# A two-layer hybrid encoder on eight cores: the end of the program written anew

## The chip, the cores and the metric

The kernel runs on all 8 cores of one Trainium2 chip. Each core runs the same program on its own share of the data and exchanges nothing with the others. The time is the device time of the slowest core in microseconds (us); the figure is the median of several executions. A profile was taken of one execution on its slowest core, core 1. Engines: PE is TensorE, DVE is VectorE, ACT is ScalarE, POOL is GpSimd, SP is SyncE, which here only issues DMAs.

## What is computed

The reference runs a prompt (4 streams of 4096 positions) and a sample (8 streams of 16 new positions) through two layers, the A layer (causal conv, RG-LRU recurrence) and then the B layer:

```python
def b_layer(x, k, v):
    q, gate = b_queries(x, b_norm, b_w_in, q_norm)   # 16 heads of 64, 2 KV heads
    o = swa(q, k, v, sinks)                          # softmax with a learned sink and ALiBi
    return x + (o * silu(gate)) @ b_w_out

def sink_softmax(s, sink):
    m = maximum(max(s), sink)
    p = exp(s - m)
    return p / (sum(p) + exp(sink - m))
```

A query of the prompt sees its own chunk of 64 keys and the two chunks before it. The sample's 16 queries see 128 cached keys and their own 16.

## The kernel before

Each core has half of one prompt stream and one sample stream. The A layer runs first, channels on the partitions. The B layer then works on `NV` = 18 tiles of 128 positions: tile 0 gives keys and values only, tiles 1 to 16 are full prompt tiles, and tile 17 is the sample tile, of which 16 rows are real (`NS` = 16). Every tile, the sample's too, is treated as 128 rows.

The B layer is a software pipeline written out by hand. Each engine has a function (`sp`, `pe`, `act`, `dve`, `pool`), and in each a function `iteration(i)` works on three tiles: the front of tile `f = i` (projections of queries, gates, keys and values), the attention of tile `a = i - 2`, and the output projection of tile `o = i - 3`. Each engine executes its instructions in the order in which they stand, and semaphores tie the engines together. Iterations 3 to 20 stand behind the A layer. Iteration 17 has the last front, that of the sample tile. Three iterations follow without a front: 18 (attention of tile 16, output of tile 15), 19 (attention of the sample tile, output of 16), and 20 (output of the sample tile).

The attention of a tile goes in four steps `st` of four heads each. PE multiplies keys with turned queries into the PSUM tile PS, 128 x 1024 (L469, four matmuls). ACT takes the exponential of it into PX (L711; the profile calls this tile PE). POOL multiplies that with the ALiBi decay and mask, EAB, into PTT as bf16 (L1143). PE multiplies PTT with the values and a column of ones into the PSUM tile PV (L482, L484, eight matmuls). DVE adds the sink to the sums (L926), takes the reciprocal (L928), scales the values by it into TMPO (L929) and multiplies that with the gate SGB into OG (L932). One PS tile serves all steps, so the scores of step `st` wait for the exponential of step `st - 1` (`s_exp`). One PV tile does too, so values wait until DVE has read the ones before (`s_den`). PTT and PX have two buffers each.

When OG of a tile is complete (`s_og`), SP turns it with a DMA transpose into OGT (L354). PE multiplies OGT with WoutB into P1 in two halves of eight matmuls (`out_proj`, L502), and DVE adds each half to the residual X1 (`resid`, L936). SP stores X1 (L386). P1 holds the gate projection of the next tile before: ACT works it into SGB with Exp, Ln and Exp (L720 to L722), DVE multiplies SGB with P1 (L940, `s_sgb`), and `out_proj` waits for that. DVE's first attention step of a tile waits until the transpose of the OG before has landed (`s_ogt`), since OG has one buffer.

Of the kernel before, what the change touches and what calls it, by code (L numbers as in the profile page):

```python
# [71 lines left out]
def build(seq=SEQ):  # L72
# [120 lines left out]
    def v3(t, n=128):  # L193
        return t[:, :].rearrange("p (c t) -> p c t", c=NCH)[:, :, 0:n]
# [65 lines left out]
    def sp():  # L260
        e = nc.sync
# [126 lines left out]
        for s in range(NSTEP):  # L388
# [39 lines left out]
        e.wait_ge(s_cstd, 32)
# [4 lines left out]
    def pe():  # L433
# [201 lines left out]
                iteration(IT_PE[s])  # L635
        e.wait_ge(s_x1, 36)
        e.wait_ge(s_sg, GF)
        for i in range(3, NV + 3):
            iteration(i)

    def act():
        e = nc.scalar
# [668 lines left out]
```

## Time and profile before

| | us |
|---|---|
| three executions | 774.49, 771.94, 776.37; median 774.49 |
| the profiled execution: device time | 774.54 |
| the profiled execution: span of core 1 | 773.5 |
| spans of the 8 cores | 764.5 to 773.5 |
| PE, DVE, ACT, POOL busy | 602.3, 602.6, 541.7, 457.0 |

Busy tenths of the page over 40 equal slices of 19.3 us each; PEclk is the granted TensorE clock in tenths, where 9 is 90% or more:

```profile
PE   2564556676587799999987797789999989999664
DVE  3575999999999999999988554278778867888743
ACT  3587969797888878887876545276777677766520
POOL 1233879686878767767665631356555555565461
PEclk9996977879889999999999799899999999999977
```

The last two slices, from 734.8 us on, hold most of the three iterations without a front. A row of a timeline below gives the start, the duration, the engine, the line of the kernel, the operation and the tiles (written <- read) and, in brackets, the idle time before it with what ended it. A group of equal instructions in a row shows one duration over all of them.

### The profile page before, as it was taken

The page shows a single profiled execution, that of the slowest core. Times are in us where ns is not written, and L with a number is a line of the kernel's source. Part 1 is how long each engine was busy: PE and PEld are TensorE (multiplying, and loading weights), DVE is VectorE, ACT ScalarE, POOL GpSimd, SP SyncE. Part 2 cuts the span into 40 slices and gives each one's busy share as a digit, 9 for nine tenths or more (in the row PEclk, how much of TensorE's full clock was granted, in tenths as well). Part 3 has the DMA queues.
Part 4 walks back from the last instruction along what each step waited for, and adds up shares of the span by engine and source line. Part 5 has one row for each costly group of instructions (what it writes and reads, how often), then busy time and mean ns, then how long its engine had stood idle before and what let it go on. Part 6 is the DMA issues. An engine that isn't in the chain of part 4 may idle for free.

```text
span 773.5 us, 13220 instructions; the slowest of 8 cores (764.5 to 773.5 us)
## 1 busy us (share of the span) xinstructions
PE 602.3 (78%) x3509; PEld 298.7 (39%) x3509; DVE 602.6 (78%) x1191; ACT 541.7 (70%) x818; POOL 457.0 (59%) x449
## 2 busy tenths in 40 slices
PE   2564556676587799999987797789999989999664
PEld 0231223333244345555544443244444444444321
DVE  3575999999999999999988554278778867888743
ACT  3587969797888878887876545276777677766520
POOL 1233879686878767767665631356555555565461
PEclk9996977879889999999999799899999999999977
DMA  7973746576573607262613356854575556743321
GB/s 147 202 156 108 184 75 180 115 169 126 132 178 73 174 32 215 81 181 82 193 56 111 92 193 117 174 96 111 136 144 108 128 119 137 114 107 92 85 54 44
DMA packets 119617, 97.08 MB, mean 126 GB/s; under 512 B 97920, under 2 KB 99736, under 8 KB 119545
## 3 DMA queue, kind: packets, MB, share of 16 engines
q1 hardware_dynamic: 114361, 86.80, 44.5%
q0 software_dynamic: 5184, 9.44, 8.0%
q8 instruction: 31, 0.51, 0.3%
q14 instruction: 41, 0.34, 0.2%
HBM read 64.28 MB, written 18.19 MB: 107 GB/s over the span
## 4 chain that ended last, share of the span: by engine, by line
issue 23%; ACT 22%; PE 20%; DVE 19%; DMA 7%; POOL 7%; SPq 1%; DVEq 1%; ACTq 0%; POOLq 0%
PE P L495 5%; PE PW L602 4%; DVE TI L1014 4%; DMA XS<-xt 4%; PE P L502 3%; ACT A L804 3%; DVE TI L1035 2%; POOL PTT L1143 2%; ACT TI L774 2%; PE XP L571 2%; ACT XNK L654 2%; DVE SS L950 2%; DVE XNK L860 2%; ACT PE L711 2%; PE PG L585 2%
## 5 line engine op out<-in xcount | busy, mean ns | idle before, releaser
L1143 POOL TENSOR_TENSOR PTT<-PE,EAB 128x1024 bf16<-128x1024 f32 x68 | 147.8, 2182 | 116.6 <-ACT PE L711 107.3
L1014 DVE SCALAR_TENSOR_TENSOR TI<-XP,PVT,TI 128x384 f32<-128x384 f32 (+1 forms) x264 | 152.5, 596 | 23.6 <-ACT TI L774 21.8
L571 PE MATMUL XP<-XNT,WinX 128*128 128x387 bf16 (+1 forms) x704 | 150.3, 365 | 14.6 <-DMA XNT<-XNK 10.5
L711 ACT ACTIVATE PE<-PS,MNEG 128x1024 f32<-128x1024 f32 x68 | 75.3, 1108 | 79.3 <-PE PS L469 77.9
L1035 DVE TENSOR_TENSOR_SCAN TI<-LA,HC,TI 128x384 f32<-128x384 f32 (+1 forms) x88 | 101.2, 1150 | 12.1 <-POOL TI L1184 11.5
L1184 POOL TENSOR_TENSOR TI<-A,TI 128x384 f32<-128x384 f32 (+1 forms) x88 | 96.6, 1097 | 15.0 <-ACT A L804 14.9
L571 PEld LDWEIGHTS XP<-XNT,WinX 128*128 128x128 bf16 x704 | 75.2, 108 | 75.9 <-issue 41.5
L617 PE MATMUL GR<-XCb,WG 128*128 128x384 bf16 (+1 forms) x176 | 46.1, 347 | 72.5 <-POOL XCb L1159 36.6
L1174 POOL TENSOR_TENSOR A<-LA 128x384 f32<-128x384 f32 (+1 forms) x88 | 90.9, 1033 | 0.0
L1159 POOL CAST XCb<-TI 128x384 bf16<-128x384 f32 (+1 forms) x88 | 47.8, 543 | 63.0 <-DVE TI L1014 62.6
L1167 POOL TENSOR_TENSOR HG<-TI,SG 128x384 bf16<-128x384 f32 (+1 forms) x48 | 46.4, 966 | 63.8 <-DVE TI L1035 47.3
L774 ACT ACTIVATE TI<-XP,PVT 128x384 f32<-128x384 f32 (+1 forms) x88 | 58.5, 666 | 33.6 <-PE XP L571 18.5
L602 PE MATMUL PW<-WoutA,HG 128*128 128x512 bf16 (+1 forms) x264 | 65.5, 393 | 19.5 <-POOL HG L1167 12.0
L495 PE MATMUL P<-WinB,XNK 128*128 128x512 bf16 x320 | 78.1, 394 | 2.4 <-DVE X L936 1.1
L502 PE MATMUL P<-WoutB,OGT 128*128 128x512 bf16 x272 | 67.0, 403 | 6.4 <-DMA OGT<-OG 6.2
L585 PE MATMUL PG<-XNT,WinG 128*128 128x384 bf16 (+1 forms) x384 | 70.5, 329 | 0.0
L791 ACT ACTIVATE GR<-GR,BAH 128x384 f32<-128x384 f32 (+1 forms) x88 | 48.6, 552 | 26.9 <-PE GR L617 26.3
L797 ACT ACTIVATE LA<-GR,CH 128x384 f32<-128x384 f32 (+1 forms) x88 | 59.4, 675 | 5.8 <-DVE TI L1035 5.8
L932 DVE TENSOR_TENSOR OG<-TMPO,SGB 128x256 bf16<-128x256 f32 x68 | 56.9, 837 | 2.3
L940 DVE TENSOR_TENSOR SGB<-SGB,P 128x1024 f32<-128x1024 f32 x17 | 20.7, 1220 | 48.0 <-ACT SGB L722 48.0
L617 PEld LDWEIGHTS GR<-XCb,WG 128*128 128x128 bf16 x176 | 15.5, 102 | 98.7 <-issue 90.6
L585 PEld LDWEIGHTS PG<-XNT,WinG 128*128 128x128 bf16 x384 | 38.4, 101 | 25.2 <-issue 3.6
(154 smaller groups left out, 1113.6 us busy)
## 6 DMA issues: line engine op xcount, KB each, us to landing
XS<-xt SPq DMA_DIRECT2D x32, 512.0 KB, 5.3
x1d<-XR SPq DMA_DIRECT2D x18, 512.0 KB, 2.9
XR<-xt SPq DMA_DIRECT2D x17, 512.0 KB, 3.8
BST<-w_in_b SPq DMA_DIRECT2D x16, 512.0 KB, 6.2
XS<-x1d SPq DMA_DIRECT2D x9, 512.0 KB, 4.1
X<-x1d SPq DMA_DIRECT2D x9, 512.0 KB, 4.0
yp<-XS SPq DMA_DIRECT2D x8, 512.0 KB, 3.0
yp<-X SPq DMA_DIRECT2D x8, 512.0 KB, 3.0
```

The costliest lines, as they stand in the source:

```text
L495: ins = e.matmul(P[:, half * 512:(half + 1) * 512], xcol(kc), WinB[:, kc, c0 + half * 512:c0 + (half + 1) * 512], start=(kc == 0), stop=(k ...
L502: ins = e.matmul(P1[:, half * 512:(half + 1) * 512], v3(OGT)[:, kc, :], WoutB[:, kc, half * 512:(half + 1) * 512], start=(kc == 0), stop=( ...
L571: ins = e.matmul(XP[s % NXP][:, 0:n + 3], WinX[:, c, kc, :], XNT[k % 2][:, kc, X0 - 3:X0 + n], start=(kc == 0), stop=(kc == NCH - 1))
L585: ins = e.matmul(PG[j % 2][:, 0:n], WinG[:, cj, kc, :], XNT[kj % 2][:, kc, X0:X0 + n], start=(kc == 0), stop=(kc == NCH - 1))
L602: ins = e.matmul(out_bank(w)[0:n, :], HG[:, (8 * (kt - FULL0) + kc) % NHG, off:off + n], WoutA[:, kc, f * 512:(f + 1) * 512], start=(kc == ...
L711: e.activation(PX[st % 2][:, :], PS[:, :], AF.Exp, bias=MNEG[:, 0:1])._wait_ge(s_sc, g + 1).then_inc(s_exp, 1)
L774: e.activation(TI[:, s % NTI, 0:n], XP[s % NXP][:, 0:n], AF.Identity, bias=PVT[:, 32 + c:33 + c], scale=PVT[:, c:c + 1])._wait_ge(s_x, s + ...
L1014: e.scalar_tensor_tensor(TI[:, s % NTI, 0:n], XP[s % NXP][:, t:t + n], PVT[:, 8 * t + c:8 * t + c + 1], TI[:, s % NTI, 0:n], ALU.mult, ALU ...
L1035: ins = e.tensor_tensor_scan(t[:, 0:n], l[:, 0:n], t[:, 0:n], HC[:, cj:cj + 1], ALU.mult, ALU.add)
L1143: e.tensor_tensor(PTT[st % 2][:, :], PX[st % 2][:, :], EAB[:, st].rearrange("p r a j q -> p (r a j q)"), ALU.mult)._wait_ge(s_exp, g + 1). ...
L1174: e.tensor_tensor(A2[:, j % NA2, 0:n], LA[:, j % NLA, 0:n], LA[:, j % NLA, 0:n], ALU.mult)._wait_ge(s_ea, j + 1).then_inc(s_a2, 1)
L1184: e.tensor_tensor(TI[:, j % NTI, 0:n], A2[:, j % NA2, 0:n], TI[:, j % NTI, 0:n], ALU.mult)._wait_ge(s_ti, j + 1).then_inc(s_b, 1)
```

## The change

Nothing is changed up to iteration 17. Iterations 18 to 20 are replaced by straight code on each engine (POOL keeps iteration 18). In it A is tile 16 and S the sample tile, 17.

- Tile A's scores use two PSUM tiles in turn, PS for steps 0 and 2, P0 for steps 1 and 3. Its values use PV for steps 0 and 2 and PM for steps 1 and 3. PE's order is new: three steps of scores may stand before the first values, and the output projection of tile 15 stands behind values 1.
- The Exp of the gate stands between ACT's exponentials of steps 1 and 2; its Ln and Exp stand between steps 2 and 3. DVE multiplies SGB with P1 behind the attention steps 0 and 1, and adds the residual of tile 15 behind step 2.
- The sample tile's attention uses its 16 queries only: 8 score matmuls of 64 columns, one exponential over 512 columns, four POOL multiplications of 128 columns each, 32 matmuls of values with 16 columns of weights, and four DVE steps on 16 partitions. The values of its four steps go into the two banks of P0, into PV and into PM.
- The sample tile's gated output is written to OGS, a buffer of its own, and turned by a DMA transpose of 16 rows into OGTS. Its output projection goes into P0 and stands right behind that of tile A, which goes into P1.
- SP issues the store of tile 15 behind the turn of tile A.

```diff
@@ sp() @@
-        for i in range(3, NV + 3):
+        for i in range(3, NV):
             iteration(i)
...
+        turn_og(A - 1)
+        e.wait_ge(s_sc, 4 * (S - NAH + 1))
+        e.wait_ge(s_kd, S + 1)
+        e.dma_start_transpose(out=K2[:, S % NAH], in_=KD[:, :, :].rearrange("p k t -> p (k t)")).then_inc(s_k2t[S % NAH], 16)
+        e.wait_ge(s_qn, S)
+        e.dma_start_transpose(out=v3(QNT[S % 3]), in_=QN[:, :]).then_inc(s_qnt[S % 3], 16)
...
+        turn_og(A)
+        store_y(A - 1)
+        e.wait_ge(s_og, 4 * S)
...
+        e.dma_start_transpose(out=v3(OGTS)[:, :, 0:NS], in_=OGS[0:NS, :]).then_inc(s_ogts, 16)
+        store_y(A)
+        store_y(S)
@@ pe() @@
+        def scores(st):
+            kvh = st // 2
+            P = PS if st % 2 == 0 else P0
+            if st >= 2:
+                e.wait_ge(s_exp, 4 * (A - 1) + st - 1)
+            elif st == 0:
+                e.wait_ge(s_exp, 4 * (A - 1))
...
+        def values(st):
+            kvh = st // 2
+            g = 4 * (A - 1) + st
+            P = PV if st % 2 == 0 else PM
+            e.wait_ge(s_pt, g + 1)
...
+            else:
+                e.wait_ge(s_den, 3 * (g - 1))
...
+        def out_proj(P, T, n, half):
+            for kc in range(NCH):
+                ins = e.matmul(P[0:n, half * 512:(half + 1) * 512], v3(T)[:, kc, 0:n],
+                               WoutB[:, kc, half * 512:(half + 1) * 512], start=(kc == 0), stop=(kc == NCH - 1))
+            ins.then_inc(s_wob, 1)
...
+        scores(0)
+        e.wait_ge(s_qn, S)
+        e.wait_ge(s_qsq, S)
+        scores(1)
+        scores(2)
+        values(0)
+        scores(3)
+        values(1)
+        e.wait_ge(s_ogt, 16 * (A - 1))
+        e.wait_ge(s_sgb, S)
+        out_proj(P1, OGT, 128, 0)
+        out_proj(P1, OGT, 128, 1)
+        values(2)
...
+        for kvh in range(2):
+            for blk, Kt in ((0, K2sp), (1, K2s)):
+                for par in range(2):
+                    c0 = par * 512 + blk * 128 + kvh * 64
+                    ins = e.matmul(PS[:, c0:c0 + 64], Kt[64 * par:64 * par + 64, kvh, :],
+                                   v3(QNT[S % 3])[64 * par:64 * par + 64, 4 * kvh:4 * kvh + 4, 0:NS], start=True, stop=True)
+        ins.then_inc(s_sc, 1)
+        values(3)
+        e.wait_ge(s_pt, 4 * (S - 1) + 1)
...
+        for t, P in ((0, P0[:, 0:512]), (1, P0[:, 512:D]), (2, PV), (3, PM)):
+            if t >= 2:
+                e.wait_ge(s_den, 3 * (4 * (S - 1) + t - 3))
+            for jj in range(4):
+                c0 = (jj % 2) * 256 + (2 * t + jj // 2) * NS
+                e.matmul(P[0:NS, jj * 65:(jj + 1) * 65], PTT[0][:, c0:c0 + NS], VAsp[:, t // 2, :],
+                         start=True, stop=False)
...
+        e.wait_ge(s_ogt, 16 * A)
...
+        out_proj(P1, OGT, 128, 0)
...
+        out_proj(P1, OGT, 128, 1)
+        e.wait_ge(s_ogts, 16)
...
+        out_proj(P0, OGTS, NS, 0)
+        out_proj(P0, OGTS, NS, 1)
@@ act() @@
+        def expo(st):
+            g = 4 * (A - 1) + st
+            e.wait_ge(s_pt, g - 1)
+            P = PS if st % 2 == 0 else P0
+            e.activation(PX[st % 2][:, :], P[:, :], AF.Exp, bias=MNEG[:, 0:1])._wait_ge(s_sc, g + 1).then_inc(s_exp, 1)
+
+        expo(0)
+        expo(1)
...
+        e.activation(T[:, :], P1[:, :], AF.Exp, scale=-1.0)._wait_ge(s_gbb, S).then_inc(s_eg, 1)
+        expo(2)
+        e.activation(T[:, :], T[:, :], AF.Ln, bias=CONSTS[:, 3:4])._wait_ge(s_eg, S).then_inc(s_lg, 1)
+        e.activation(T[:, :], T[:, :], AF.Exp, scale=-1.0)._wait_ge(s_lg, S).then_inc(s_sig, 1)
+        expo(3)
+        e.wait_ge(s_pt, 4 * (A - 1) + 3)
+        e.activation(PX[0][:, 0:512].rearrange("p (r c) -> p r c", r=2), PS[:, :].rearrange("p (r c) -> p r c", r=2)[:, :, 0:256],
+                     AF.Exp, bias=MNEG[:, 0:1])._wait_ge(s_sc, 4 * (S - 1) + 1).then_inc(s_exp, 1)
@@ dve() @@
+        e.wait_ge(s_sgb, A)
+        e.wait_ge(s_ogt, 16 * (A - 1))
+        attn(PV, SGB[A % 3], OG, 128, 4 * (A - 1), 0)
+        attn(PM, SGB[A % 3], OG, 128, 4 * (A - 1) + 1, 1)
+        e.tensor_tensor(SGB[S % 3][:, :], SGB[S % 3][:, :], P1[:, :], ALU.mult)._wait_ge(s_sig, S).then_inc(s_sgb, 1)
+        attn(PV, SGB[A % 3], OG, 128, 4 * (A - 1) + 2, 2)
+        resid(A - 1, P1, 128, 0)
+        resid(A - 1, P1, 128, 1)
+        attn(PM, SGB[A % 3], OG, 128, 4 * (A - 1) + 3, 3)
...
+        attn(P0, SGB[S % 3], OGS, NS, 4 * (S - 1), 0)
+        attn(P0[:, 512:D], SGB[S % 3], OGS, NS, 4 * (S - 1) + 1, 1)
+        attn(PV, SGB[S % 3], OGS, NS, 4 * (S - 1) + 2, 2)
+        attn(PM, SGB[S % 3], OGS, NS, 4 * (S - 1) + 3, 3)
+        resid(A, P1, 128, 0)
+        resid(A, P1, 128, 1)
+        resid(S, P0, NS, 0)
+        resid(S, P0, NS, 1)
@@ pool() @@
-        for i in range(3, NV + 3):
+        for i in range(3, NV + 1):
             iteration(i)
+        e.wait_ge(s_pvm, 4 * (NV - 3) + 3)
+        e.wait_ge(s_exp, 4 * (NV - 2) + 1)
+        for par in range(2):
+            for blk in range(2):
+                c0 = par * 256 + blk * 128
+                ins = e.tensor_tensor(PTT[0][:, c0:c0 + 128].rearrange("p (s j q) -> p s j q", s=4, j=2),
+                                      PX[0][:, c0:c0 + 128].rearrange("p (s j q) -> p s j q", s=4, j=2),
+                                      EAB[:, :, par, blk, :, 0:NS], ALU.mult)
+        ins.then_inc(s_pt, 1)
```

`attn(P, G, OGx, n, g, st)` is DVE's attention step of before with its PSUM tile, gate, output and number of partitions as arguments, and `resid(o, P, n, h)` likewise.

## Rows read from the trace of the kernel before

**Rows 1.** span and mean granted TensorE clock of each core
```profile
core 1: 773.5 us, clock 0.920
...
core 5: 772.3 us, clock 0.918
```

**Rows 2.** chain of waits on core 1, 715 to 774 us, shares by line
```profile
by line: PE P L502 27.4%; issue 18.5%; POOL PTT L1143 17.3%; DMA OGT<-OG 10.6%; DVE OG L932 4.9%; ACT PE L711 3.7%; DVE TMPO L929 3.0%; PE PV L482 2.6%; DVE SS L950 2.3%; PE PS L469 2.0%; PE PV L484 1.6%; DVE SMO L928 1.3%; DVE SMO L926 1.2
```

**Rows 3.** timeline of PE, core 1: start, duration, instruction, count, [idle <-releaser]
```profile
719.15 3.61 PE L502 MATMUL P<-WoutB,OGT 128*128 128x512 bf16 x16 [1.29 <-DMA OGT<-OG]
...
728.68 0.39 PE L469 MATMUL PS<-QNT,K 64*128 64x256 bf16 x4 [0.16 <-issue]
...
734.55 0.61 PE L469 MATMUL PS<-QNT,K 64*128 64x256 bf16 x4 [1.02 <-ACT PE L711]
735.10 5.51 PE L502 MATMUL P<-WoutB,OGT 128*128 128x512 bf16 x16
...
750.39 4.69 PE L502 MATMUL P<-WoutB,OGT 128*128 128x512 bf16 x16
...
764.65 6.07 PE L502 MATMUL P<-WoutB,OGT 128*128 128x512 bf16 x16 [4.88 <-DMA OGT<-OG]
```

**Rows 4.** the same timeline for ACT
```profile
729.11 1.11 ACT L711 ACTIVATE PE<-PS,MNEG 128x1024 f32<-128x1024 f32 x1 [4.14 <-PE PS L469]
730.12 1.01 ACT L720 ACTIVATE SGB<-P 128x1024 f32<-128x1024 f32 x1
731.17 1.15 ACT L721 ACTIVATE SGB<-SGB,CONSTS 128x1024 f32<-128x1024 f32 x1
732.35 1.06 ACT L722 ACTIVATE SGB<-SGB 128x1024 f32<-128x1024 f32 x1
```

**Rows 5.** the same timeline for POOL
```profile
730.30 2.28 POOL L1143 TENSOR_TENSOR PTT<-PE,EAB 128x1024 bf16<-128x1024 f32 x1 [2.84 <-ACT PE L711]
734.49 4.38 POOL L1143 TENSOR_TENSOR PTT<-PE,EAB 128x1024 bf16<-128x1024 f32 x2 [1.91 <-ACT PE L711]
742.41 2.12 POOL L1143 TENSOR_TENSOR PTT<-PE,EAB 128x1024 bf16<-128x1024 f32 x1 [3.54 <-PE PV L484]
```

**Rows 6.** the same timeline for DVE
```profile
733.44 1.22 DVE L940 TENSOR_TENSOR SGB<-SGB,P 128x1024 f32<-128x1024 f32 x1 [2.84 <-ACT SGB L722]
...
735.43 1.46 DVE L932 TENSOR_TENSOR OG<-TMPO,SGB 128x256 bf16<-128x256 f32 x1
...
740.96 0.16 DVE L926 TENSOR_TENSOR SMO<-PV,SINKE 128x4 f32<-128x4 f32 x1 [1.54 <-PE PV L484]
...
742.16 0.68 DVE L936 TENSOR_TENSOR X<-X,P 128x512 f32<-128x512 f32 x1
742.76 0.15 DVE L926 TENSOR_TENSOR SMO<-PV,SINKE 128x4 f32<-128x4 f32 x1
...
743.62 1.19 DVE L932 TENSOR_TENSOR OG<-TMPO,SGB 128x256 bf16<-128x256 f32 x1
...
760.74 0.42 DVE L932 TENSOR_TENSOR OG<-TMPO,SGB 128x256 bf16<-128x256 f32 x1
...
770.76 0.69 DVE L936 TENSOR_TENSOR X<-X,P 128x512 f32<-128x512 f32 x1 [1.82 <-PE P L502]
```

**Rows 7.** the same timeline for SP, which issues the DMAs
```profile
730.73 1.22 SPq L354 DMA_TRANSPOSE OGT<-OG  x1
...
761.32 1.24 SPq L354 DMA_TRANSPOSE OGT<-OG  x1
```

**Rows 8.** core 1, a stretch: PE, PEld, DVE, ACT, POOL busy; clock; DMA
```profile
766.00:768.00 2.00, 2.00 (x6) 0.62 (x5) 0.00 (x0) 0.00 (x0) 0.00 (x0) 0.50 0.00 0
```

**Rows 9.** DMA issues, 700 to 774 us: engine, op, count, us to landing
```profile
K<-KD SPq DMA_TRANSPOSE x3, 2.3
```

**Rows 10.** groups by shape, core 1: count, busy us, mean ns, idle before
```profile
L1174 POOL TENSOR_TENSOR A<-LA 128x288 f32<-128x288 f32 x8 | 5.3, 668 | 0.0
...
L1065 DVE TENSOR_TENSOR XR<-XR,PW 16x512 f32<-16x512 f32 x1 | 0.7, 676 | 5.7 <-DMA XR<-xs 5.7
```

More of the change, by code:

```diff
@@ L177, in build @@
     X1T = [XNK[1], XNK[2], sb("X1T2", [128, D], BF16)]
+    OGS, OGTS = XNK[0], XNK[1]
     ePA = ExitStack()
@@ L637, in pe @@
         e.wait_ge(s_sg, GF)
-        for i in range(3, NV + 3):
+        for i in range(3, NV):
             iteration(i)
+        A, S = NV - 2, NV - 1
+        K2c, K2p, VAc, VAp = kvslots(A)
+        K2s, K2sp, VAs, VAsp = kvslots(S)
+        def scores(st):
[5 more added lines that the diff above has]
+                e.wait_ge(s_exp, 4 * (A - 1))
+            for blk, Kt in ((0, K2p), (1, K2c)):
+                for par in range(2):
+                    c0 = par * 512 + blk * 256
+                    ins = e.matmul(P[:, c0:c0 + 256], Kt[64 * par:64 * par + 64, kvh, :],
+                                   v3(QNT[A % 3])[64 * par:64 * par + 64, 2 * st:2 * st + 2, :], start=True, stop=True)
+            ins.then_inc(s_sc, 1)
@@ new lines, in values @@
+        def values(st):
[3 more added lines that the diff above has]
+            e.wait_ge(s_pt, g + 1)
+            if st == 0:
+                e.wait_ge(s_va, A + 1)
+                e.wait_ge(s_den, 3 * g)
+            elif st == 1:
+                e.wait_ge(s_kn, NV)
+                e.wait_ge(s_va, NV)
+                e.wait_ge(s_vout, 2)
+                e.wait_ge(s_sqk, NV)
+            else:
+                e.wait_ge(s_den, 3 * (g - 1))
+            for jj in range(4):
+                c0 = (jj % 2) * 512 + (jj // 2) * 128
+                e.matmul(P[:, jj * 65:(jj + 1) * 65], PTT[st % 2][:, c0:c0 + 128], VAp[:, kvh, :],
+                         start=True, stop=False)
+                ins = e.matmul(P[:, jj * 65:(jj + 1) * 65], PTT[st % 2][:, c0 + 256:c0 + 384],
+                               VAc[:, kvh, :], start=False, stop=True)
+            ins.then_inc(s_pvm, 1)
@@ new lines, in pe @@
+        ins.then_inc(s_sc, 1)
+        values(3)
+        e.wait_ge(s_pt, 4 * (S - 1) + 1)
+        e.wait_ge(s_exp, 4 * (S - 1))
+        for t, P in ((0, P0[:, 0:512]), (1, P0[:, 512:D]), (2, PV), (3, PM)):
+            if t >= 2:
+                e.wait_ge(s_den, 3 * (4 * (S - 1) + t - 3))
+            for jj in range(4):
+                c0 = (jj % 2) * 256 + (2 * t + jj // 2) * NS
+                e.matmul(P[0:NS, jj * 65:(jj + 1) * 65], PTT[0][:, c0:c0 + NS], VAsp[:, t // 2, :],
+                         start=True, stop=False)
+                ins = e.matmul(P[0:NS, jj * 65:(jj + 1) * 65], PTT[0][:, c0 + 128:c0 + 128 + NS], VAs[:, t // 2, :],
+                               start=False, stop=True)
+            ins.then_inc(s_pvm, 1)
@@ L641, in act @@
+        e.wait_ge(s_ogt, 16 * A)
+        e.wait_ge(s_y, 2 * (A - 1) - 1)
+        out_proj(P1, OGT, 128, 0)
+        e.wait_ge(s_y, 2 * (A - 1))
+        out_proj(P1, OGT, 128, 1)
+        e.wait_ge(s_ogts, 16)
+        e.wait_ge(s_den, 3 * (4 * (S - 1) + 2))
+        out_proj(P0, OGTS, NS, 0)
+        out_proj(P0, OGTS, NS, 1)
     def act():
@@ L827, in act @@
         e.wait_ge(s_hst, 2)
-        for i in range(3, NV + 3):
+        for i in range(3, NV):
             iteration(i)
+        A, S = NV - 2, NV - 1
+        T = SGB[S % 3]
+        def expo(st):
[5 more added lines that the diff above has]
+        expo(1)
+        e.wait_ge(s_og, 4 * (S - 3))
+        e.activation(T[:, :], P1[:, :], AF.Exp, scale=-1.0)._wait_ge(s_gbb, S).then_inc(s_eg, 1)
[6 more added lines that the diff above has]
+                     AF.Exp, bias=MNEG[:, 0:1])._wait_ge(s_sc, 4 * (S - 1) + 1).then_inc(s_exp, 1)
     def dve():
@@ L1215, in pool @@
         e.wait_ge(s_hst, 2)
-        for i in range(3, NV + 3):
+        for i in range(3, NV + 1):
             iteration(i)
+        e.wait_ge(s_pvm, 4 * (NV - 3) + 3)
+        e.wait_ge(s_exp, 4 * (NV - 2) + 1)
+        for par in range(2):
+            for blk in range(2):
[4 more added lines that the diff above has]
+        ins.then_inc(s_pt, 1)
     sp()
```

44 lines of the change are left out of this document (42 added, 2 removed).

## Prediction

> **What bounds the kernel now.** First the cores: they exchange nothing, core 1 is the slowest with 773.5 us, core 5 follows with 772.3 [rows 1], so the sum goes by core 1. The changed code begins at the scores of tile 16, at 728.68 [rows 3]; all before it stays, and the question is how long the remaining 773.5 - 728.68 = 44.8 us become. The chain of waits from 715 us on names no single engine: output projections 27%, issue 19%, POOL's multiplications 17%, the turn of OG 11% [rows 2]. That is a latency chain, each engine waiting for the next. So I read the timelines of the engines next to each other and rebuild them in the new order.
>
> In the old order the three output projections start at 735.10, 750.39 and 764.65 [rows 3]. Each is held by the attention step ahead of it, and between the second and the third lies a full attention of the sample tile.
>
> **The change part by part, on core 1.** I use these durations: exponential 1.11; gate Exp, Ln, Exp with starts 1.05 and 1.18 apart [rows 4]; POOL's multiplication 2.12 (2.28 where DVE got in just ahead of it) [rows 5]; a DVE attention step 1.28 alone, 742.76 to 743.62 and 0.42; a residual half 0.60 from start to start [rows 6].
>
> *Scores in two banks.* Scores 1 no longer wait for exponential 0, so ACT runs exponential 1 at 730.12, where it ran the gate's Exp, and the gate's Exp at 731.13. POOL's first multiplication stays at 730.30 to 732.58. Exponential 2 needs its PX buffer and starts behind it, at 732.66; Ln 1.01 later at 733.67, the last Exp 1.18 later at 734.85, done at 735.91. In rows 4 it ends at 733.41, so the gate is 2.5 us later. Exponential 3 ends at 736.9. POOL gains: its second multiplication starts at 732.6 instead of 734.49, the third at 734.7, the fourth at 737.0, done at 739.2 instead of 744.5 (742.41 and 2.12) [rows 5].
>
> *DVE holds the gate.* This is the term that eats most of what POOL gains. DVE's attention step 0 waits until the turn of tile 15's OG has landed: issued at 730.73 [rows 7], and from issue to its first user takes 3.33 (761.32 to 764.65) [rows 3, 7], so 734.06. Before, that was hidden behind the gate, now it is first. Its last operation, the multiplication into OG, would start at 734.9, when POOL's third multiplication has begun. That operation takes 0.42 with POOL idle, but 1.46 and 1.19 beside POOL, and then ends some 0.28 after POOL's instruction (743.62 + 1.19 = 744.81 against 742.41 + 2.12 = 744.53) [rows 5, 6]. So it ends at 737.1. Step 1 follows, and its last operation at 738.0 falls into POOL's fourth: done at 739.5. Only then DVE multiplies the gate, 1.22 [rows 6], done at 740.7, and the output projection of tile 15 starts at 740.8 instead of 735.10.
>
> The other bound: DVE gets in ahead of POOL's third instruction. Step 0 is then done at 735.3, and POOL's third runs from some 735.0 to 737.1. Step 1, whose values are ready at 735.5, reaches its multiplication into OG at 736.4, inside that third instruction, and ends at 737.4; the gate is done at 738.6, the projection starts at 738.7. Bounds of this term: 738.7 to 740.8. I take 740.8, as POOL is ahead by 0.2 us.
>
> The page SBUF — State Buffer of the Trainium skill (Who interferes with whom) says that a DVE instruction with two SBUF inputs and a GpSimd instruction that reads SBUF exclude each other, and that issue order decides who blocks. By this rule DVE's one blocked operation here is the multiplication into OG; the gate multiplication with its PSUM operand is free. A reader who took both operations at their free durations would start the projection at 738.7 or earlier; the trace agrees with the page.
>
> *Projection of tile 15, and what stands behind it.* Three rows have this work at 5.51, 4.69 and 6.07, one with a warm engine has 3.61 [rows 3]; during the slow one the granted clock was 0.50, the level of 1.2 GHz [rows 8]. PE has next to nothing between 735.5 and 740.8, as ahead of the row of 6.07 (4.88 idle), so I take 6.07: done at 746.9. Values 2 stand behind it, and DVE takes them up 0.35 after the projection's end (735.10 + 5.51 = 740.61 to 740.96) [rows 3, 6], at 747.25. Step 2 takes 1.20 to the next start, two residual halves 0.60 each, step 3 1.28: OG of tile 16 is complete at 750.9. Before, it was at 746.6, so here the new order is 4.3 us behind.
>
> *Projection of tile 16.* From the end of the multiplication into OG to PE it takes 3.49 (760.74 + 0.42 to 764.65): start at 754.4. I take 6.07 again, done at 760.5; the lower end is 4.69.
>
> *The sample tile in one pass.* Its eight short score matmuls run at 747.3, the exponential over half the columns takes 0.6 (half of 1.11), done at 748.3. POOL's four multiplications of 128 columns: no such row. Below: a quarter of the elements of half a tile each, 4 x 2.12 / 8 = 1.1. Above: each as long as a multiplication of 288 columns, 0.67 [rows 10], 2.7. I take 1.5, since the costs in rows 5 and 10 are near proportional to columns: done at 749.9. The values follow within 1.5 us, the last of them behind step 3 of tile 16, and none of this holds DVE, which is free at 750.9. DVE's four steps cost as much on 16 partitions as on 128: the addition of 16 x 512 took 676 ns [rows 10], the one of 128 x 512 0.68 [rows 6]. So 4 x 1.33 with the wait between them: 756.3. The turn of 16 rows has no row: the turn of KD, a quarter of the elements of OG, takes 2.3 to land [rows 9], a full one 3.1 to 3.33. I take 2.5 with issue, ready for PE at 758.9, bounds 758.7 to 759.8. That is under the 760.5 at which PE is free, so the entire sample pass is hidden beside the turn and projection of tile 16. Its slack is 1.6 us; had the projection of tile 16 taken 4.69, it would be late by nothing to 0.7.
>
> *The last projection and the end.* PE comes out of the one before at full speed, so 16 matmuls cost 3.6 as at 719.15 [rows 3]: 764.1. Below: 3.4, since PE is warm from the start; above: 6.07, if the clock has not risen. The last residual half and the store behind it take 773.5 - 770.76 = 2.74 [rows 1, 6]. The end is at 766.8.
>
> **The sum.** 766.8 instead of 773.5, 6.7 us less. The profiled execution took 774.54, 1.04 above its span, and stands at the median of 774.49. The forecast is 774.5 - 6.7 = 767.8. Core 5, whose tail starts some 2.3 us earlier and whose turn of tile 15 lands later against it, stays behind core 1 by about 1 us by the same working, so the slowest core does not change.
>
> **Rivals.** *DVE gets in, or the clock is kinder* (20 in 100). DVE's step 0 passes ahead of POOL's third instruction, which needs only 0.2 us (2.1 sooner), and the projection of tile 15 takes 5.51 (0.6 sooner): 765.1. For it: 0.2 us is within the differences between cores. Against: DVE's start hangs on the landing of the turn, which varies little, 3.1 median.
>
> *The sample's pass is not hidden* (12). POOL takes 2.7, and the turn of 16 rows lands as late as a full one. Values come at 751.5, DVE ends at 757.2, the turn is ready at 760.7, and with POOL's instructions catching step 3 of tile 16 by up to 1 us, 761.7: PE starts 1.2 late, 769.0. For it: four instructions with short runs, and no row of either. Against: 1.6 us of slack.
>
> *Half speed to the end* (8): gain within 0.5%. If the clock stays at 0.50 through all 48 matmuls (6.83 each by 512 columns at 1.2 GHz), that adds 0.8 + 0.8 + 3.2: 772.6. Against: in rows 3 it rose within each projection, only one of the three stayed slow for most of it.
>
> *POOL's small multiplications are dear* (3): slower than before. Should a view with runs of 16 elements cost POOL by the run, 3.6 us or more for each of four, the sample's turn would come 11 us later than planned and the time pass 778.4. It decides from about 4 x 3.6 = 14.4 us on; the same work on 1024 columns takes 2.12, which speaks strongly against.
>
> That the pass of 16 queries doesn't save what its name says is part of the sum: DVE, the turn and the projection cost nearly the full amount, and the gain is that they lie beside the work of tile 16.
>
> **How the numbers follow.** Forecast 57, the rivals 20, 12, 8 and 3. Within 0.5% (3.9 us, about what a measurement of this kernel can tell from no change) lies the half-speed case alone, 8; faster holds 89; slower 3. The range reaches from the first rival with a projection of tile 16 of 4.69 on top (765.1 - 1.1) to the half-speed case a little over half applied (767.8 + 2.8); outside lie some 2 in 10. The executions before differ by 0.3% to either side of their median, which is within it.
>
> **What would show it.** In the trace after: the gate's last Exp ends 7.2 us behind the first scores of tile 16 (735.91 - 728.68); DVE's first two multiplications into OG last some 2 and 1.5 us, ending behind POOL's third and fourth instruction; the projections start 12.1, 25.7 and 31.8 us behind those scores; the third directly follows the second at about 0.21 us a matmul; the rest of the span is 38.1 us. The forecast is wrong if the third projection waits for its turn, or if the first starts before 11 us.

## The result, and the profile after

The changed kernel takes 766.7 us (median; forecast 767.8) where the kernel before takes 774.65. The ratio is 0.9888, 95% interval 0.9857 to 0.9919: faster by 1.1%, between 0.8 and 1.4%. The medians are over five executions each; the ratio leaves out the one slow execution of each kernel (779.65 and 813.44 us). One execution of each was profiled.

The view of cores comes first, as ahead of the forecast: span of each core and its granted TensorE clock, the kernel after.

```profile
core 1: 759.4 us, clock 0.937
...
core 5: 764.1 us, clock 0.926
...
core 7: 765.3 us, clock 0.926
```

Core 1 is no longer the slowest; core 7 is. Against [rows 1] core 1 has lost 14.1 us, and 5.9 of them lie in code that wasn't changed: its first scores of tile 16 came at 722.81 instead of 728.68. So spans are no good measure of this change, and from here on I use the **tail** of a core: its span less the start of the first scores of tile 16, the first changed instruction. On core 1 before it is 773.5 - 728.68 = 44.8. In the mean over the 8 cores it is 46.3 before and 38.6 after: 7.7 us less.

PE of core 7, the kernel after. The line numbers are those of the new kernel: L686 are scores, L707 values, L715 output projections, L742 and L753 the sample tile's scores and values. OGS and OGTS lie in buffers that are free by then, and the profile calls both XNK.

```profile
725.94 0.39 PE L686 MATMUL PS<-QNT,K 64*128 64x256 bf16 x4
726.17 0.38 PE L686 MATMUL P<-QNT,K 64*128 64x256 bf16 x4
727.63 0.39 PE L686 MATMUL PS<-QNT,K 64*128 64x256 bf16 x4 [1.08 <-ACT PE L965]
...
739.11 6.22 PE L715 MATMUL P<-WoutB,OGT 128*128 128x512 bf16 x16 [5.99 <-DVE SGB L1276]
...
748.67 0.19 PE L753 MATMUL P<-VAC,PTT 128*16 128x65 bf16 x1 [2.51 <-POOL PTT L1411]
...
752.85 6.18 PE L715 MATMUL P<-WoutB,OGT 128*128 128x512 bf16 x16 [3.04 <-DMA OGT<-OG]
758.96 3.62 PE L715 MATMUL P<-WoutB,XNK 128*16 128x512 bf16 x16
```

Compare with [rows 3], each counted from the first scores. Before, the three projections start at 6.4, 21.7 and 36.0; after, at 13.2, 26.9 and 33.0. The first is nearly 7 us later: PE stands idle for 5.99 us until DVE has multiplied the gate (L1276). The second is 5 us later. (On core 1 itself they start at 12.1, 24.9 and 30.2 after.) The gain comes from the third alone. It follows the second with nothing between, where before a whole attention of the sample tile and its turn lay in between.

DVE of core 7, in the idle time of PE (L1265 multiplies into OG, L1276 is the gate):

```profile
727.67 2.30 DVE L1080 TENSOR_TENSOR OG<-TMPO,SGB 128x256 bf16<-128x256 f32 x1
733.44 0.16 DVE L1259 TENSOR_TENSOR SMO<-PV,SINKE 128x4 f32<-128x4 f32 x1 [3.47 <-DMA OGT<-OG]
...
734.30 2.20 DVE L1265 TENSOR_TENSOR OG<-TMPO,SGB 128x256 bf16<-128x256 f32 x1
...
737.41 0.43 DVE L1265 TENSOR_TENSOR OG<-TMPO,SGB 128x256 bf16<-128x256 f32 x1
737.75 1.22 DVE L1276 TENSOR_TENSOR SGB<-SGB,P 128x1024 f32<-128x1024 f32 x1
```

ACT and POOL of core 7 (L973 is the gate's last Exp, L1331 POOL's multiplications for tile 16, L1411 those for the sample tile):

```profile
731.97 1.06 ACT L973 ACTIVATE SGB<-SGB 128x1024 f32<-128x1024 f32 x1
```

```profile
727.57 8.66 POOL L1331 TENSOR_TENSOR PTT<-PE,EAB 128x1024 bf16<-128x1024 f32 x4 [2.62 <-ACT PE L965]
746.68 1.74 POOL L1411 TENSOR_TENSOR PTT<-PE,EAB 128x128 bf16<-128x128 f32 x4 [10.45 <-ACT PE L976]
```

The gate is ready at 733.03, and DVE multiplies it at 737.75. In between DVE first waits for the turn of tile 15 (3.47 idle), then its first multiplication into OG takes 2.20 and ends at 736.50. POOL's four instructions, now back to back, end at 736.23. DVE ends 0.27 behind POOL, as it ended 0.28 behind in [rows 5, 6].

There are two patterns among the cores, and that matters below. Where the last multiplication into OG of tile 15 starts just before POOL's first instruction of tile 16, it takes 0.42, and the turn lands early: cores 1 and 7 before, cores 1, 3 and 5 after. Elsewhere it starts just behind, waits for POOL's instruction (2.30 in the first line of DVE above), and the turn is issued and lands 2.0 us later.

### The profile page after: what moved, and what is told of

It reads as the page before. It is cut to its first block, busy times and chain, and to the rows that moved or that the text cites. A ratio compares the mean times of both kernels' runs of the same rounds, so it can differ in the third digit from the quotient of the medians.

```text
span 765.3 us, 13190 instructions; the slowest of 8 cores (750.9 to 765.3 us)
## 1 busy us (share of the span) xinstructions
PE 594.5 (78%) x3501; PEld 295.7 (39%) x3501; DVE 599.4 (78%) x1191; ACT 538.9 (70%) x815; POOL 450.5 (59%) x449
## 3 DMA queue, kind: packets, MB, share of 16 engines
q1 hardware_dynamic: 113353, 86.57, 44.8%
## 4 chain that ended last, share of the span: by engine, by line
issue 23%; ACT 21%; PE 21%; DVE 21%; POOL 6%; DMA 6%; SPq 1%; DVEq 1%; ACTq 0%; POOLq 0%
PE P L526 6%; DVE TI L1162 5%; PE PW L633 3%; ACT A L931 3%; PE P L533 3%; POOL TI L1372 3%; DMA XS<-xt 2%; DVE TI L1183 2%; PE P L715 2%; ACT LA L924 2%; ACT TI L901 2%; ACT L931 2%; ACT PE L838 2%; DMA OGT<-OG 2%; DVE XNK L1008 2%
## 5 line engine op out<-in xcount | busy, mean ns | idle before, releaser
L1331 POOL TENSOR_TENSOR PTT<-PE,EAB 128x1024 bf16<-128x1024 f32 x64 | 139.0, 2181 | 104.4 <-ACT PE L838 101.7
L602 PE MATMUL XP<-XNT,WinX 128*128 128x387 bf16 (+1 forms) x704 | 144.4, 355 | 18.3 <-DMA XNT<-XNK 9.9
L1183 DVE TENSOR_TENSOR_SCAN TI<-LA,HC,TI 128x384 f32<-128x384 f32 (+1 forms) x88 | 97.8, 1112 | 12.2 <-POOL TI L1372 11.5
L838 ACT ACTIVATE PE<-PS,MNEG 128x1024 f32<-128x1024 f32 x60 | 66.5, 1108 | 57.6 <-PE PS L500 56.0
L602 PEld LDWEIGHTS XP<-XNT,WinX 128*128 128x128 bf16 x704 | 73.5, 106 | 77.1 <-issue 41.3
L526 PE MATMUL P<-WinB,XNK 128*128 128x512 bf16 x320 | 76.3, 388 | 2.5 <-DVE XS L1084 1.5
L918 ACT ACTIVATE GR<-GR,BAH 128x384 f32<-128x384 f32 (+1 forms) x88 | 48.8, 555 | 23.4 <-PE GR L648 22.8
L1080 DVE TENSOR_TENSOR OG<-TMPO,SGB 128x256 bf16<-128x256 f32 x60 | 51.6, 860 | 2.1
L533 PE MATMUL P<-WoutB,OGT 128*128 128x512 bf16 x224 | 50.7, 379 | 1.6 <-DMA OGT<-OG 1.6
L616 PEld LDWEIGHTS PG<-XNT,WinG 128*128 128x128 bf16 x384 | 38.1, 100 | 24.4 <-issue 2.3
```

The costliest lines, as they stand in the source:

```text
L526: ins = e.matmul(P[:, half * 512:(half + 1) * 512], xcol(kc), WinB[:, kc, c0 + half * 512:c0 + (half + 1) * 512], start=(kc == 0), stop=(k ...
L602: ins = e.matmul(XP[s % NXP][:, 0:n + 3], WinX[:, c, kc, :], XNT[k % 2][:, kc, X0 - 3:X0 + n], start=(kc == 0), stop=(kc == NCH - 1))
L616: ins = e.matmul(PG[j % 2][:, 0:n], WinG[:, cj, kc, :], XNT[kj % 2][:, kc, X0:X0 + n], start=(kc == 0), stop=(kc == NCH - 1))
L838: e.activation(PX[st % 2][:, :], PS[:, :], AF.Exp, bias=MNEG[:, 0:1])._wait_ge(s_sc, g + 1).then_inc(s_exp, 1)
L1183: ins = e.tensor_tensor_scan(t[:, 0:n], l[:, 0:n], t[:, 0:n], HC[:, cj:cj + 1], ALU.mult, ALU.add)
```

## The experiments

One table of the tails first, each the mean over the 8 cores of one profiled execution, with the start of the three projections behind the first scores of tile 16 (range over the cores; where the trace lacks the first matmul of a projection, its start is up to 0.4 too late; e4, e5 and e8 were executed once and have no ratio):

| kernel | tail us | projection of 15 | of 16 | of the sample | ratio to before |
|---|---|---|---|---|---|
| before | 46.3 | 6.4 to 8.0 | 21.5 to 24.5 | 35.6 to 38.6 | |
| the change | 38.6 | 12.1 to 13.5 | 24.9 to 27.5 | 30.2 to 33.3 | 0.9888 (0.9857 to 0.9919) |
| e1 gate first | 34.1 | 8.5 to 9.1 | 21.4 to 22.8 | 26.9 to 28.4 | 0.9862 (0.9828 to 0.9896) |
| e2 one pass only | 35.8 | 6.4 to 8.0 | 20.8 to 24.1 | 27.9 to 30.9 | 0.9879 (0.9852 to 0.9907) |
| e3 two banks only | 50.2 | 12.1 to 13.6 | 25.7 to 27.5 | 40.9 to 43.0 | 1.0062 (1.0038 to 1.0086) |
| e4 POOL twice | 39.1 | 12.1 to 13.5 | 25.0 to 28.9 | 31.1 to 34.2 | |
| e5 PE kept busy | 35.5 | 12.1 to 13.2 | 23.2 to 25.0 | 27.9 to 30.2 | |
| e6 gate first, PE kept busy | 30.9 | 8.5 to 8.8 | 19.6 to 20.0 | 24.3 to 24.7 | 0.9832 (0.9781 to 0.9884) |
| e7 residual behind | 31.2 | 8.5 to 8.8 | 18.8 to 20.4 | 24.4 to 25.0 | 0.9852 (0.9789 to 0.9914) |
| e8 POOL out of the way | 36.2 | 10.0 to 11.8 | 23.5 to 25.1 | 29.0 to 30.7 | |

My theory after the result: the sample's one pass brings all the gain; the two banks and the new order around them cost, since DVE holds the gate and the gate holds the first projection; PE's low clock costs another 2 us in each of the first two projections. The rival: the two banks bring part of the gain, and the late first projection is of no consequence.

**e1, one instruction moved on DVE.**

```diff
+        e.tensor_tensor(SGB[S % 3][:, :], SGB[S % 3][:, :], P1[:, :], ALU.mult)._wait_ge(s_sig, S).then_inc(s_sgb, 1)
         e.wait_ge(s_sgb, A)
         e.wait_ge(s_ogt, 16 * (A - 1))
         attn(PV, SGB[A % 3], OG, 128, 4 * (A - 1), 0)
         attn(PM, SGB[A % 3], OG, 128, 4 * (A - 1) + 1, 1)
-        e.tensor_tensor(SGB[S % 3][:, :], SGB[S % 3][:, :], P1[:, :], ALU.mult)._wait_ge(s_sig, S).then_inc(s_sgb, 1)
```

> The changed kernel with one DVE instruction moved: the multiplication of the sample's gate stands ahead of attention step 0 of tile 16, not behind step 1. Times from the first scores of tile 16. Theory (DVE holds the gate, and the gate holds the projection of tile 15): that projection starts at 8.6 instead of 12.1 to 13.2 (gate's last Exp ends at 7.2, 1.22 for the multiplication), and everything behind it moves with it: the tail is 34.5 to 35.5 instead of 38.6 in the mean of the cores, 3.5 to 4.5 us less. Rival (the projection is held by something else, the order on DVE only moves the wait): tail within 0.5 of 38.6.

PE of core 7 (first scores at 728.09) in e1:

```profile
736.84 5.92 PE L715 MATMUL P<-WoutB,OGT 128*128 128x512 bf16 x16 [1.40 <-DVE SGB L1272]
750.79 5.77 PE L715 MATMUL P<-WoutB,OGT 128*128 128x512 bf16 x16 [3.56 <-DMA OGT<-OG]
756.49 3.62 PE L715 MATMUL P<-WoutB,XNK 128*16 128x512 bf16 x16
```

The projection starts 8.75 behind the scores instead of 12.1 to 13.5, the tail is 34.1 instead of 38.6. That is 4.4 less, within the 3.5 to 4.5 expected, though 34.1 lies just under the 34.5 that was given as the lower end. The rival of e1 is out. One instruction's place was worth 4.4 us of tail. The ratio against the kernel before is lower than that of the change, though the intervals overlap.

**e2, the one pass of the sample tile only.** Iteration 18 as before on every engine, then the sample's part of the change. Its scores stand behind values 3 and wait for exponential 3, its third group of values for attention step 3 of tile 16, as both tiles use PS and PV. SP stores tile 15 ahead of the turn of tile 16, as before.

```diff
-        for i in range(3, NV):
+        for i in range(3, NV + 1):
             iteration(i)
...
-        scores(0)
...
-        values(3)
```

> Only the second half of the change: tile 16 as in the kernel before (one bank for scores, one for values, iteration 18 unchanged), the sample tile in one pass with its own turn. Theory (the part with two banks loses time since it delays the projection of tile 15, the one pass brings all the gain): the projection of tile 15 starts at 6.4 to 8.0, that of tile 16 at 21.5 to 24.5, the tail is 33 to 36, below the 38.6 of the whole change. Rival (the two banks bring part of the gain): tail above 38.6, up to 46.3 less the one pass.

**e3, the two banks only.** Tile 16 as in the change, then iterations 19 and 20 as before in place of the sample tile's part. The store of tile 15 stands ahead of the turn here too.

```diff
         values(2)
...
         values(3)
...
+        iteration(NV + 1)
+        iteration(NV + 2)
```

> Only the first half of the change: tile 16 with two banks each and the new order on PE, ACT and DVE, the sample tile as before in four steps of 128 rows. Theory: the projection of tile 15 starts at 12.1 to 13.2, tile 16's OG is complete some 3 to 4.5 later than before, and the tail is 49 to 51 instead of 46.3: slower than before by 0.4 to 0.6%. Rival (the two banks save POOL's waits and with them time): tail under 46.3.

PE of the slowest core, the output projections alone; first e2, core 7, first scores at 727.96, then e3, core 6, first scores at 727.22:

```profile
735.54 6.15 PE L522 MATMUL P<-WoutB,OGT 128*128 128x512 bf16 x16 [1.09 <-DMA OGT<-OG]
...
751.14 5.19 PE L704 MATMUL P<-WoutB,OGT 128*128 128x512 bf16 x16
...
758.21 3.61 PE L704 MATMUL P<-WoutB,XNK 128*16 128x512 bf16 x16 [1.88 <-DMA XNK<-XNK]
```

```profile
740.39 4.99 PE L686 MATMUL P<-WoutB,OGT 128*128 128x512 bf16 x16 [5.98 <-DVE SGB L1216]
...
753.33 5.35 PE L504 MATMUL P<-WoutB,OGT 128*128 128x512 bf16 x16 [2.34 <-DMA OGT<-OG]
...
768.10 6.48 PE L504 MATMUL P<-WoutB,OGT 128*128 128x512 bf16 x16 [4.84 <-DMA OGT<-OG]
```

These two split the change, but for the place of that store, which neither has. The one pass alone has a tail of 35.8, 10.5 us below before and 2.8 below the whole change. The two banks alone have 50.2, 3.9 above before, and the kernel is slower by 0.6% (0.4 to 0.9). The tail's two parts are -10.5 and +3.9, in sum -6.6 against -7.7 measured. They don't simply add. One reason is that in e2 the third projection waits 1.8 to 2.5 for the sample's turn (1.88 above), which the whole change hides; what the store's place does is not shown. By time e2 is not separable from the change (0.9879 against 0.9888), as the start of the tail differs more between executions than they do. The tails separate them by 2.8 us, though each is one profiled execution.

**e4, POOL's multiplications for the sample tile twice.** POOL also waits for values 3 of tile 16, as the added ones overwrite the buffer that those read.

```diff
-        e.wait_ge(s_pvm, 4 * (NV - 3) + 3)
+        e.wait_ge(s_pvm, 4 * (NV - 3) + 4)
         e.wait_ge(s_exp, 4 * (NV - 2) + 1)
+        for par in range(2):
+            for blk in range(2):
+                c0 = par * 256 + blk * 128
+                e.tensor_tensor(PTT[1][:, c0:c0 + 128].rearrange("p (s j q) -> p s j q", s=4, j=2),
+                                PX[0][:, c0:c0 + 128].rearrange("p (s j q) -> p s j q", s=4, j=2),
+                                EAB[:, :, par, blk, :, 0:NS], ALU.mult)
         for par in range(2):
```

> The changed kernel with POOL's four short multiplications of the sample tile done twice, the first time into a buffer that nobody reads (1.74 us more of POOL). Theory (the sample's pass lies beside the turn and the projection of tile 16, with some 1.6 us of slack): the tail stays within 0.5 of 38.6. Rival (the pass is on the path): the tail is 40.3.

The tail is 39.1, 0.5 longer: just at the theory's bound, with the rival's at 40.3. The mean hides two things, which the patterns of cores tell apart. On those with an early turn of tile 15 (1, 5 and 7) the tail is 37.7, against 38.0 in the change. But the sample's pass no longer fits there. PE waits 0.54 to 0.73 for its turn, in the change not at all; here core 7:

```profile
756.42 3.61 PE L715 MATMUL P<-WoutB,XNK 128*16 128x512 bf16 x16 [0.54 <-DMA XNK<-XNK]
```

The sample's turn is issued 1.6 later against that of tile 16 than in the change, so some 1.0 of that was slack and the rest was paid. The tail doesn't show it, as the first two projections were shorter on these cores than on cores 3 and 5 of the change. On the five other cores the tail is 39.9 against 38.9. There the turn of tile 16 is slow, as SP and PE of core 3 show:

```profile
745.91 1.22 SPq L436 DMA_TRANSPOSE OGT<-OG  x1
```

```profile
751.04 4.24 PE L715 MATMUL P<-WoutB,OGT 128*128 128x512 bf16 x11 [2.42 <-DMA OGT<-OG]
```

From issue to PE it takes 5.1 there and 5.0 to 5.4 on all five, against 3.6 on the three others and 3.3 to 3.9 in the change. So that microsecond was lost in a transfer, not in waiting for POOL. Why the transfer is slow I can't say; POOL's added instructions may shift it against something else.

**e5, PE kept busy** with matmuls that nobody reads.

```diff
         values(1)
+        e.wait_ge(s_exp, 4 * (A - 1) + 3)
+        for _ in range(12):
+            e.matmul(PS[:, 0:512], WoutB[:, 0, 0:128], WoutB[:, 0, 0:512], start=True, stop=True)
         e.wait_ge(s_ogt, 16 * (A - 1))
```

The same stands, 6 and 8 of them, ahead of the sample's values and ahead of the wait for tile 16's turn.

> The changed kernel with matmuls that nobody reads in PE's idle times: 12 of 512 columns behind values 1 of tile 16, 6 ahead of the sample's values, 8 behind them, all into PS. Theory (the clock falls in these idle times and makes the first two projections slow): the projections of tiles 15 and 16 take 3.6 to 4.5 each instead of 5.7 and 5.8 in the mean, the tail is 34.5 to 36.5 instead of 38.6. Rival (the projections' length is set by something else, or the clock falls all the same): both stay at 5 to 6.4 and the tail at 38.6 or above.

PE of core 2 in e5, first scores at 726.99 (L731, L751 and L764 are the added ones), and two stretches of the same core: PE, PEld, DVE, ACT and POOL busy with counts, granted clock, DMA share, GB/s:

```profile
733.98 5.31 PE L731 MATMUL PS<-WoutB 128*128 128x512 bf16 x12
740.15 3.61 PE L715 MATMUL P<-WoutB,OGT 128*128 128x512 bf16 x16 [0.86 <-DVE SGB L1283]
745.11 1.46 PE L751 MATMUL PS<-WoutB 128*128 128x512 bf16 x6 [0.52 <-ACT PE L983]
748.07 1.90 PE L764 MATMUL PS<-WoutB 128*128 128x512 bf16 x8
751.71 3.61 PE L715 MATMUL P<-WoutB,OGT 128*128 128x512 bf16 x16 [1.75 <-DMA OGT<-OG]
755.97 3.61 PE L715 MATMUL P<-WoutB,XNK 128*16 128x512 bf16 x16 [0.64 <-DMA XNK<-XNK]
```

```profile
735.00:737.00 2.00, 2.00 (x7) 0.66 (x5) 1.97 (x2) 0.07 (x1) 1.94 (x2) 0.50 0.72 139
...
741.00:743.00 2.00, 2.00 (x11) 0.93 (x10) 0.00 (x0) 0.00 (x0) 0.00 (x0) 1.00 0.00 0
```

The added matmuls take the slow stretch upon themselves (clock 0.50), and the projection behind them runs at 1.00. All 24 projections of the 8 cores but one take 3.61 (core 3's second takes 5.30, behind 1.97 of idle); in the change the first two take 4.9 to 6.4. For comparison, the change on core 7 in two stretches of its first projection:

```profile
741.00:743.00 2.00, 2.00 (x6) 0.68 (x5) 0.00 (x0) 0.00 (x0) 0.00 (x0) 0.50 0.00 0
743.00:745.00 2.00, 2.00 (x8) 0.73 (x7) 0.00 (x0) 0.00 (x0) 0.00 (x0) 0.64 0.00 0
```

The tail falls by 3.1 to 35.5, not by the 4 or more that two faster projections bring: now the third projection waits for the sample's turn, 0.64 above and 0.6 to 1.3 on seven of the cores. The bound has moved there.

**e6, both.** The gate first as in e1; 8 and 4 added matmuls into PM around values 0 and scores 3, 7 into PS behind values 1, 7 and 10 around the sample's values.

```diff
         scores(2)
+        e.wait_ge(s_kn, NV)
+        e.wait_ge(s_va, NV)
+        e.wait_ge(s_vout, 2)
+        e.wait_ge(s_sqk, NV)
+        for _ in range(8):
+            e.matmul(PM[:, :], WoutB[:, 0, 0:128], WoutB[:, 0, 0:512], start=True, stop=True)
         values(0)
```

> Both together: the gate's multiplication first on DVE, and matmuls that nobody reads in PE's idle times (8 and 4 into PM around values 0 and scores 3, 7 behind values 1, 7 and 10 around the sample's values, into PS). Theory (gate and clock are two terms of one chain and add up, until the sample's turn becomes the bound): projections start at 8.6, 19.7 and 24.1, the first two 3.6 long, the third waits for the sample's turn; tail 30 to 31.5, faster than before by 1.8 to 2.3%. Rival (they overlap): tail 33.5 to 34.5, as with the gate alone.

PE of the slowest core, core 5, first scores at 727.29:

```profile
736.04 3.61 PE L715 MATMUL P<-WoutB,OGT 128*128 128x512 bf16 x16 [0.16 <-DVE SGB L1287]
...
747.14 3.61 PE L715 MATMUL P<-WoutB,OGT 128*128 128x512 bf16 x16 [0.85 <-DMA OGT<-OG]
752.00 3.61 PE L715 MATMUL P<-WoutB,XNK 128*16 128x512 bf16 x16 [1.25 <-DMA XNK<-XNK]
```

The starts are within 0.6 of the theory's, and the tail (30.9) is in its range. All of the 24 projections take 3.61. The two terms add up: 4.4 and 3.1 in e1 and e5, 7.6 together. With a median of 759.4 us against 773.3 in the same session, ratio 0.9832 (0.9781 to 0.9884), this kernel beats the one before by 1.7%, just under the 1.8 to 2.3% expected. In the tail it is also ahead of the change, by 7.6 us.

**e7, tile 15's residual behind attention step 3** in the kernel of e6.

```diff
         attn(PV, SGB[A % 3], OG, 128, 4 * (A - 1) + 2, 2)
-        resid(A - 1, P1, 128, 0)
-        resid(A - 1, P1, 128, 1)
         attn(PM, SGB[A % 3], OG, 128, 4 * (A - 1) + 3, 3)
+        resid(A - 1, P1, 128, 0)
+        resid(A - 1, P1, 128, 1)
```

> The kernel of e6 with DVE's two residual halves of tile 15 behind attention step 3 of tile 16 instead of ahead of it, so that tile 16's OG is complete 1.2 sooner. Theory (in e6 the sample's turn is the bound, and DVE's work ahead of that is the same in sum): the projection of tile 16 starts up to 1.2 sooner, the third does not, tail within 0.5 of e6. Rival (the projection of tile 16 is still the bound): tail 1.2 shorter than e6.

The tail is 31.2, within 0.5 of e6. But the theory is only half shown. The second projection starts 1.0 sooner on one core alone (core 3, 18.8); there the third starts no sooner (24.5 against 24.3 to 24.7 in e6), as the theory says. What the theory didn't see is that PE, done sooner, idles 2.17 there and comes back at the low clock:

```profile
745.77 5.30 PE L715 MATMUL P<-WoutB,XNK 128*16 128x512 bf16 x16 [2.17 <-DMA XNK<-XNK]
```

```profile
747.00:749.00 2.00, 2.00 (x6) 0.69 (x5) 0.43 (x1) 0.00 (x0) 0.00 (x0) 0.50 0.00 0
```

So the one core that got the sooner start has the longest tail, 32.6 against 30.8 to 31.4. On the seven others the turn of tile 16 takes 4.5 to 5.0 from issue to PE instead of 3.3 to 3.5 in e6, and eats the gain. The DMA issues on the slowest core, with the time to landing, first the change (749.4 to 753.0), then e7 (739.2 to 744.0):

```profile
yp<-X SPq DMA_DIRECT2D x1, 512.0 KB, 2.9
OGT<-OG SPq DMA_TRANSPOSE x1, 3.1
```

```profile
yp<-X SPq DMA_DIRECT2D x1, 512.0 KB, 4.3
OGT<-OG SPq DMA_TRANSPOSE x1, 4.4
```

Turn and store of tile 15's output are in flight together in both, and in e7, as in e4, both are slow. Their order and spacing are much the same (the store is issued 1.5 to 2.3 behind the turn in the change, 1.33 to 1.35 in e7 and e4, also on their four cores with a quick turn, and 1.33 on cores of e6 where the turn took 3.3), so spacing alone doesn't explain it. The cause stays open.

**e8, POOL out of DVE's way.** POOL's multiplications of steps 2 and 3 of tile 16 on 16 columns instead of 1024. The rest of the product is left out, so the output is not that of the layer.

```diff
-                    e.tensor_tensor(PTT[st % 2][:, :], PX[st % 2][:, :], EAB[:, st].rearrange("p r a j q -> p (r a j q)"),
+                    w_ = 16 if a == NV - 2 and st >= 2 else D
+                    e.tensor_tensor(PTT[st % 2][:, 0:w_], PX[st % 2][:, 0:w_], EAB[:, st].rearrange("p r a j q -> p (r a j q)")[:, 0:w_],
```

> The changed kernel with POOL's multiplications of steps 2 and 3 of tile 16 cut to 16 of 1024 columns each (the rest of the product is left out). Theory (DVE's multiplications into OG wait for POOL's instruction to end): the first two of tile 16 take 0.42 instead of 2.1 to 2.2 and 0.42 to 1.46, and the projection of tile 15 starts at 9.5 where the turn of tile 15 lands early, at 11.5 where it lands late, instead of 12.1 and 13.2. Rival (they are long for another reason): durations and starts as in the changed kernel.

DVE of core 4 in e8, first scores at 724.64, a core with a late turn:

```profile
732.14 0.16 DVE L1259 TENSOR_TENSOR SMO<-PV,SINKE 128x4 f32<-128x4 f32 x1 [3.46 <-DMA OGT<-OG]
...
733.01 0.42 DVE L1265 TENSOR_TENSOR OG<-TMPO,SGB 128x256 bf16<-128x256 f32 x1
...
734.33 0.42 DVE L1265 TENSOR_TENSOR OG<-TMPO,SGB 128x256 bf16<-128x256 f32 x1
734.67 1.21 DVE L1276 TENSOR_TENSOR SGB<-SGB,P 128x1024 f32<-128x1024 f32 x1
```

On all 8 cores both multiplications into OG now take 0.42, and the projection starts at 10.0 to 10.4 on the cores with an early turn (9.5 expected) and at 11.4 or 11.8 on the others (11.5 expected). So POOL's instruction is what made them long; the rows before only suggested it by the times at which they end. By these runs the late first projection (12.1 to 13.5 instead of 6.4 to 8.0) falls into two: the gate's place on DVE, behind two attention steps and their waits, 3.6 to 4.5 (e1), of which POOL's blocking is 1.8 to 2.1 (e8); and the later gate itself, the rest, since e1 still starts at 8.5 to 9.1.

## Why the prediction was right, and where it missed

**The mechanism and its size.** The forecast was made for core 1, a core with an early turn. Like for like: on cores with an early turn the tail went from 44.6 (cores 1 and 7 before) to 38.0 (1, 3 and 5 after), 6.6 less, forecast 6.7. On the others it went from 46.9 to 38.9, 8.0 less. That the first is so close to the forecast is in part luck: core 1 itself went from 44.8 to 36.6, 8.2 less, since its first two projections took 4.95 and 5.39 where the sum has 6.07 twice.

**The gate.** Its last Exp was to end 7.2 behind the first scores; on core 7 it ends 7.09 behind (731.97 + 1.06 - 725.94). The projection of tile 15 was to start at 12.1: on the three cores with an early turn it starts at 12.10. On those, both multiplications into OG were held by POOL as forecast, the second for 1.46. On core 7 only the first is, since the later turn moves the second out of POOL's last instruction. e8 shows what hangs on this: 1.8 to 2.1 us of the start. The page SBUF — State Buffer of the Trainium skill (Who interferes with whom) has it that of a DVE instruction with two SBUF inputs and a GpSimd instruction that reads SBUF, the one issued later is blocked; the traces agree.

**The projections' clock.** I took 6.07 twice; measured are 4.9 to 6.4 and 5.4 to 6.3. e5 and e6 show that it is the granted clock: with most of PE's idle time filled they took 3.61, on all cores but one.

**The sample tile's pass.** POOL's four instructions take 1.74 (1.5 taken, bounds 1.1 and 2.7), DVE's four steps 5.06 from 749.42 to 754.48 (5.3 taken), the turn of 16 rows lands within 2.5:

```profile
XNK<-XNK SPq DMA_TRANSPOSE x1, 2.5
```

Issued at 755.02 it is there at 757.5; PE comes free at 758.96. The slack is 1.4 us, 1.6 forecast. By e4 it is about 1.0 on the cores with an early turn, whose projection of tile 16 was shorter there (5.4 to 5.6) than the 6.07 of the sum. The pass was hidden, but with less to spare than forecast.

**What missed.** The step that the slowest core does not change: it went from core 1 to core 7. Core 1's first scores were at 728.68 before and at 722.81 after, in code that nothing touched; the mean over the cores of this start lies between 719.5 and 723.4 in the ten kernels, with the kernel before at the upper end. I had taken the start from one profiled execution as fixed. Core 7 has a late turn, so its own numbers (13.2, 26.9, 33.0, tail 39.4) all lie 1.1 to 1.3 above the forecast of 12.1, 25.7, 31.8 and 38.1; the prediction knew of such cores only in a remark on core 5. The total came out at 766.7 to 767.8 partly because a start 2.7 us earlier (725.94 to 728.68) outweighed this. That the total is so close is luck to this extent. What sets the start of the tail in a given execution stays open.

Of the rivals, the first (DVE gets in, kinder clock) did not happen in its first half: no core got in ahead of POOL. Core 1 shows the second half, 4.95 and 5.39, and a tail of 36.6. The second (the pass is not hidden) didn't happen either: on no core of the change does PE wait for the sample's turn. The third (half speed to the end) is out: the last projection takes 3.62 on all cores. That POOL's short multiplications are dear is out with 1.74 for four. (The 778.4 given for that rival is not what its 11 us less the 1.6 of slack give, which is 767.8 + 9.4 = 777.2.)

## What to carry to other kernels

A change that replaces several stages at once can hide a loss inside a gain: here one half brought 10.5 us of tail, the other cost 3.9, and moving one instruction on DVE gave 4.4 back. In a chain of engines, ask of each instruction what is queued behind it and who waits there. An instruction that someone waits for (the gate) goes ahead of those that only fill time, and if a wait on a DMA stands ahead of it, that wait is now its own. When only the end of a program is changed, measure from the first changed instruction on each core, since the start of that stretch differs by more than the change.

## What the runs showed of the hardware that I had not expected

PE's idle gaps cost more than their own length: with the gaps filled, 16 matmuls of 512 columns took 3.61 in place of 4.9 to 6.4, and the low clock then fell upon work that nobody waits for. Such filling costs nothing here, as PE had nothing else to do, and it made the cores alike: tails of 30.7 to 31.1 in e6, where the change has 36.6 to 39.7. What idle time is left still matters: on one core of e5 and one of e7, behind 1.97 and 2.17 of idle, a projection took 5.30 again, while another core of e5 kept its 3.61 behind 2.01.

Whether DVE's multiplication into OG starts up to 0.13 us before or up to 0.14 us behind POOL's decides over 2 us, and it goes on from there: with the OG of tile 15 the turn lands 2.0 us later, and DVE waits for it. In the same program, cores fall into one or the other pattern in one execution.

The turn of 128 x 1024 took 3.3 to 4.1 us from issue to PE in the other runs of the changed code, and 4.5 to 5.4 on twelve cores of e4 and e7, without a cause that I could name. In e7 that was enough to eat the gain of a better order of instructions.
